# Expert results scaled at eviction and added into the residual by accumulating gathers

## The diff under test

GpSimd's gathers now add into X, and the weights act earlier, when a unit's result is evicted. For that each slot's weight is worked out once per layer: VectorE splits the weights into three bf16 parts, sixteen matmuls spread them over the slots, and VectorE adds the parts up again. A tile's second gather waits until its first has landed; `TURN_ORDER` keeps three tiles under way. The combine on VectorE is gone, both engines share the copies of the turned tiles, the first two weight chunks of the next layer are fetched when the last units but two and but one have done their gate and up products, and the loop over units is unrolled on ScalarE and VectorE. Blocks beyond the 24 units use weight buffer 2.

```diff
+        TURN_ORDER = [(0, 0), (1, 0), (2, 0)] + [at for t in range(T) for at in ((t, 1), (t + 3, 0)) if at[0] < T]
...
+                for c in range(2):
+                    sp.wait_ge(gu_done, UNITS - QUAD_UNITS + c + 1)
+                    with sp.If(l < DEPTH - 1):
+                        load_first(nc.s_assert_within(l + 1, 1, DEPTH - 1,
+                                                      skip_runtime_bounds_check_because="the branch has l + 1 < DEPTH"), c)
                 for i in range(QUAD_UNITS):
                     store_y(UNITS - QUAD_UNITS + i, unit_block(QUADS - 1, i), i)
...
-                for t in range(T):
-                    for k in range(2):
-                        pool.indirect_dma_start(
-                            out=back[t][k], out_offset=None, in_=ys_dram,
-                            in_offset=bass.IndirectOffsetOnAxis(ap=dest_i[:, k, t:t + 1], axis=0)
-                        ).then_inc(back_in[t], 16)
+                for t, k in TURN_ORDER:
+                    if k == 1:
+                        pool.wait_ge(back_in[t], 16)
+                    pool.indirect_dma_start(
+                        out=X[:, t, :], out_offset=None, in_=ys_dram,
+                        in_offset=bass.IndirectOffsetOnAxis(ap=dest_i[:, k, t:t + 1], axis=0),
+                        compute_op=ALU.add).then_inc(back_in[t], 16)
...
+                def weights_to_slots():
+
+                    pe.wait_ge(v2p, 9)
+                    for k in range(2):
+                        for t in range(T):
+                            m = pe.matmul(bank(7)[:, 0:3 * SLOT_ROWS].rearrange("p (i n) -> p i n", i=3),
+                                          row_hot_w[:, k, :, t], w_hot[:, k, :, :, t],
+                                          start=(k == 0 and t == 0), stop=(k == 1 and t == T - 1))
+                    m.then_inc(p2v, 1)
...
-                    act.activation(yb[:, s, 0:HALF], bank(6), ACT.Copy).then_inc(y_lo, 1)
+                    act.activation(yb[:, s, 0:HALF], bank(6), ACT.Copy, scale=scale).then_inc(y_lo, 1)
...
-                        act.wait_ge(back_used, t + 1)
+                        act.wait_ge(back_in[t], 32)
                         norm_tile(t, T + t + 1)
...
+                chain(dve.tensor_copy(w_parts[:, 0, :, :], wts[:, :, :]))
+                chain(dve.tensor_tensor(w_rest, wts[:, :, :], w_parts[:, 0, :, :], ALU.subtract))
+                chain(dve.tensor_copy(w_parts[:, 1, :, :], w_rest))
+                chain(dve.tensor_tensor(w_parts[:, 2, :, :], w_rest, w_parts[:, 1, :, :], ALU.subtract))
+                for k in range(2):
+                    chain(dve.tensor_tensor(blk_one, blk_of_slot, slot_at[:, 1:2, k * T:(k + 1) * T].to_broadcast([P, SLOT_ROWS, T]),
+                                            ALU.is_equal))
+                    chain(dve.tensor_tensor(w_hot[:, k, :, :, :], blk_one.unsqueeze(1).to_broadcast([P, 3, SLOT_ROWS, T]),
+                                            w_parts[:, :, k, :].unsqueeze(2).to_broadcast([P, 3, SLOT_ROWS, T]), ALU.mult))
+                chain(dve.tensor_copy(row_hot_w, row_hot))
+                dve.sem_inc(v2p, 1)
...
-                    dve.tensor_copy(yb[:, s, HALF:], bank(7)).then_inc(y_hi, 1)
+                    dve.tensor_scalar(yb[:, s, HALF:], bank(7), scale, None, ALU.mult).then_inc(y_hi, 1)
...
-                    for k in range(2):
-                        chain(dve.scalar_tensor_tensor(X[:, t, :], back[t][k], wts[:, k, t:t + 1],
-                                                       X[:, t, :], ALU.mult, ALU.add))
```

More of the change, by code:

```diff
@@ L251, in trunk @@
         back_in = [sem(f"back_in{t}") for t in range(T)]
-        back_used = sem("back_used")
+        slot_weights = sem("slot_weights")
         block = ctx.enter_context(nc.Block())
@@ L503, in trunk @@
         idx_cur = g(16740, 1, dt=I32)
+        w_cur = g(16741, 1)
+        slot_w = g(16928, SLOT_ROWS)
+        row_hot_w = g(12288, T * P, dt=BF16).rearrange("p (k n t) -> p k n t", k=2, n=P)
+        w_hot = g(2592, 3 * T * SLOT_ROWS, dt=BF16).rearrange("p (k i n t) -> p k i n t", k=2, i=3, n=SLOT_ROWS)
+        w_parts = g(3552, 3 * T, dt=BF16).rearrange("p (i k t) -> p i k t", i=3, k=2)
+        w_rest = g(3584, 2, T)
+        blk_one = g(3616, T * SLOT_ROWS // 2, dt=BF16).rearrange("p (n t) -> p n t", n=SLOT_ROWS)
         xg = g(4096, QUAD_UNITS, D)
@@ L510, in trunk, with weights_of @@
         UNIT_W = ((0,), (1,), (2, 3))
+        OVER_W = 2
         def gu_bank(s):
             return bank((2, 3, 5)[s])
+        def weights_of(block):
+            return slot_w[:, block:block + 1]
         def unit_block(q, i):
             return QUAD_SINGLES * q + i if i < QUAD_SINGLES else SINGLES + q
-        back = [(g(0, T // 2, D)[:, t, :] if t < T // 2 else g(12288, T // 2, D)[:, t - T // 2, :], YT[:, t, :])
-                for t in range(T)]
+        TURN_ORDER = [(0, 0), (1, 0), (2, 0)] + [at for t in range(T) for at in ((t, 1), (t + 3, 0)) if at[0] < T]
         @block.sync
@@ L529, in _, with load_first @@
                              x_in[0, 2 * i * P:(2 * i + 2) * P, :].rearrange("(t p) d -> p t d", p=P)).then_inc(x_in_sem[i], 16)
[L531 to L536, removed]
+            def load_first(l, c):
+                a, b = CHUNKS[c][0][0]
+                sp.dma_start(WR[:, c, :, 0:b - a], w_in[l, :, a:b].rearrange("(k p) n -> p k n", p=P)).then_inc(first_w, 16)
+            for c in range(2):
+                load_first(0, c)
             sp.dma_start(gains_dram[0:DEPTH, :], norm_mix).then_inc(gains_in, 16)
@@ L668, in _ @@
                         settled(sp, gu_done, u)
-                        load_gu(which, 0)
+                        load_gu(which, OVER_W)
                         settled(sp, dn_done, u)
-                        load_dn(which, 0)
+                        load_dn(which, OVER_W)
                         store_y(u, u, 0)
@@ L675, in _ @@
                     sp.wait_ge(y_out[s], 16 * QUADS)
-                with sp.If(l < DEPTH - 1):
-                    load_first(nc.s_assert_within(l + 1, 1, DEPTH - 1,
-                                                   skip_runtime_bounds_check_because="the branch has l + 1 < DEPTH"))
                 with sp.If(l > DEPTH - 2):
@@ L752, in _ @@
                 pool.wait_ge(idx_ready, 2)
+                pool.wait_ge(slot_weights, 1)
                 n_over = pool.value_load(over_i[0:1, 0:1], min_val=0, max_val=OVER)
@@ L758, in _ @@
                         pool.tensor_copy(idx_cur, idx_i[:, bass.ds(u, 1)]).then_inc(over_idx, 1)
-                        settled(pool, over_idx, j + 1)
+                        pool.tensor_copy(w_cur, slot_w[:, bass.ds(u, 1)]).then_inc(over_idx, 1)
+                        settled(pool, over_idx, j * 2 + 2)
                         pool.indirect_dma_start(
@@ L1298, in quad_of @@
                             turn_x_hi(u + 1, nx)
+                        if first and i == 0:
+                            weights_to_slots()
                         if finish:
@@ L1314, in _ @@
                         turn_x_hi(j + UNITS, 0)
-                        gate_up(j + UNITS, UNIT_W[0], 0, j + (QUADS + 1))
+                        gate_up(j + UNITS, (OVER_W,), 0, j + (QUADS + 1))
                         turn_a(j + UNITS, 0)
-                        down(j + UNITS, UNIT_W[0], 0, j + (QUADS + 1))
+                        down(j + UNITS, (OVER_W,), 0, j + (QUADS + 1))
                 barrier(pe, PHASE["experts"])
@@ L1365, in take_tile @@
                     take(copy_to(HT[:, b:b + 4, t * P:(t + 1) * P]))
[L1367 to L1371, removed]
             tr = Ring()
@@ L1683, in gate, with take_y @@
                     act.activation(sg[:, s, :], gu_bank(s)[:, 0:FF], ACT.Silu).then_inc(gate_done, 1)
-                def take_y(u, s, n):
+                def take_y(u, s, n, scale):
                     act.wait_ge(dn_done, u + 1)
                     wait_later(act, y_out[s], n * 16)
-                    act.activation(yb[:, s, 0:HALF], bank(6), ACT.Copy).then_inc(y_lo, 1)
+                    act.activation(yb[:, s, 0:HALF], bank(6), ACT.Copy, scale=scale).then_inc(y_lo, 1)
                 take_x(0, 0)
@@ L1697, in quad_of @@
                             take_x(u + 1, nx)
+                        if first and i == 1:
+                            act.wait_ge(slot_weights, 1)
                         if not (first and i == 0):
[L1699 to L1706, removed]
+                            before_q = q if i else q - 1
+                            take_y(u - 1, before_, before_q, weights_of(unit_block(before_q, before_)))
+                for q in range(QUADS):
+                    quad_of(q, first=(q == 0), last=(q == QUADS - 1))
+                take_y(UNITS - 1, QUAD_UNITS - 1, QUADS - 1, weights_of(unit_block(QUADS - 1, QUAD_UNITS - 1)))
                 act.wait_ge(idx_ready, 2)
@@ L1714, in _ @@
                         gate(j + UNITS, 0)
```

(65 more changed lines are left out.)

## The computation

```python
# slot_tok, slot_w: which token a slot of an expert's block holds, and its weight
xs = h[slot_tok].reshape(n_blocks, MOE_BLOCK, d)
ys = lax.map(expert_block, (xs, block_e)).reshape(n_slots, d)   # SwiGLU of one expert per block
y_ffn = segment_sum(ys * slot_w[:, None], slot_tok, num_segments=t)
x = x + y_ffn          # then the RMSNorm of the next layer, or the final one
```

## Where the time went without the edit

| what | before |
|---|---|
| median of three runs | 2563.99 us (2562.85 to 2568.65) |
| profiled execution | 2559.61 us, span 2557.8 us |
| TensorE busy | 2312.9 us (90%) |
| VectorE busy | 1205.5 us (47%) |
| ScalarE busy | 896.1 us (35%) |
| GpSimd busy | 176.9 us (7%) |
| chain that ended last | TensorE 62%, VectorE 13%, DMA 8% |

### Profiler output for the unedited kernel

The page is one execution under the profiler, slowest core; times in us unless marked ns, Lnnn a source line. Parts: engine busy times, 40 slices in busy tenths (PEclk is TensorE's granted clock), DMA queues, the critical chain, the costliest instruction groups (busy, mean ns, idle before and its releaser), DMA issues.

```text
span 2557.8 us, 29586 instructions
## 1 busy us (share of the span) xinstructions
PE 2312.9 (90%) x10142; PEld 1285.4 (50%) x10142; DVE 1205.5 (47%) x2666; ACT 896.1 (35%) x1842; POOL 176.9 (7%) x355
## 2 busy tenths in 40 slices
PE   5999989788999999999589998997989999899993
PEld 3476434555665554444246654445656655444442
DVE  4435288876663341111333445788766623311115
ACT  2122278864552111111222313797645511111113
POOL 0000032000000000000200000410000000000002
PEclk9999999899999989999799999998999999899996
DMA  6110001220100059999710001014010010799995
GB/s 255 28 52 27 33 14 43 80 63 1 50 1 28 33 216 371 422 423 422 297 43 30 33 27 37 14 52 129 2 50 1 1 36 33 302 408 422 422 414 214
DMA packets 101106, 353.79 MB, mean 138 GB/s; under 512 B 20246, under 2 KB 39660, under 8 KB 76396
## 3 DMA queue, kind: packets, MB, share of 16 engines
q1 hardware_dynamic: 89456, 310.15, 31.2%
q0 software_dynamic: 11520, 41.95, 4.3%
HBM read 296.03 MB, written 55.91 MB: 138 GB/s over the span
## 4 chain that ended last, share of the span: by engine, by line
PE 62%; DVE 13%; issue 8%; DMA 8%; ACT 6%; POOL 1%; SPq 1%; PEldq 1%; PEld 1%; DVEq 0%; ACTq 0%; POOLq 0%
PE bank L802 10%; PE bank L1259 9%; PE bank L1152 9%; DMA w_ring<-in_expert_w_up 7%; PE bank L882 6%; PE bank L791 6%; PE bank L805 5%; PE bank L1280 4%; PE bank L914 4%; ACT group_arena L1540 3%; DVE group_arena L2006 2%; DVE residual L2385 1%; PE bank L1169 1%; PE bank L1214 1%; DVE group_arena L1781 1%
## 5 line engine op out<-in xcount | busy, mean ns | idle before, releaser
L802 PE MATMUL bank<-w_ring,normed_cols 128*128 128x260 f32 (+4 forms) x1280 | 436.9, 494 | 10.7 <-ACT heads_cols L1565 8.9
L802 PEld LDWEIGHTS bank<-w_ring,normed_cols 128*128 128x128 f32 x1280 | 239.4, 193 | 180.1 <-issue 153.4
L805 PE MATMUL bank<-normed_cols,w_ring 128*128 128x512 f32 x640 | 281.1, 599 | 7.1 <-ACT group_arena L1442 6.2
L791 PE MATMUL bank<-ident,group_arena 128*128 128x128 f32 (+1 forms) x1200 | 183.4, 295 | 113.6 <-DVE group_arena L1781 91.2
L1259 PE MATMUL bank<-w_ring,group_arena 128*128 128x512 f32 x512 | 227.5, 597 | 7.5 <-DMA w_ring<-in_expert_w_up 4.0
L1152 PE MATMUL bank<-w_ring,heads_cols 128*128 128x512 f32 x512 | 225.5, 595 | 2.0 <-DVEq L261 2.0
L791 PEld LDWEIGHTS bank<-ident,group_arena 128*128 128x128 f32 (+1 forms) x1200 | 146.7, 150 | 158.3 <-issue 80.4
L805 PEld LDWEIGHTS bank<-normed_cols,w_ring 128*128 128x128 f32 x640 | 122.0, 193 | 158.7 <-issue 150.8
L882 PE MATMUL bank<-group_arena 96*128 96x512 f32 (+7 forms) x384 | 155.8, 510 | 25.1 <-ACTq L1430 13.1
L1280 PE MATMUL bank<-heads_cols,group_arena 128*64 128x512 f32 (+1 forms) x512 | 173.8, 596 | 2.8 <-DVE group_arena L2344 2.8
L2344 DVE COPY group_arena<-bank 128x256 f32<-128x256 f32 x48 | 20.3, 424 | 320.9 <-PE bank L1267 320.9
(11 more groups left out here) (351 smaller groups left out, 3024.7 us busy)
## 6 DMA issues: line engine op xcount, KB each, us to landing
heads_cols<-in_expert_w_down SPq DMA_DIRECT2D x64, 1024.0 KB, 13.3
w_ring<-in_expert_w_gate SPq DMA_DIRECT2D x32, 1024.0 KB, 17.0
w_ring<-in_expert_w_up SPq DMA_DIRECT2D x32, 1024.0 KB, 19.1
normed_cols<-in_expert_w_gate SPq DMA_DIRECT2D x32, 1024.0 KB, 14.7
normed_cols<-in_expert_w_up SPq DMA_DIRECT2D x32, 1024.0 KB, 16.7
expert_rows<-group_arena SPq DMA_DIRECT2D x48, 512.0 KB, 13.5
w_ring<-in_w_in SPq DMA_DIRECT2D x6, 2048.0 KB, 9.0
expert_rows<-heads_cols SPq DMA_DIRECT2D x1, 8192.0 KB, 27.7
```

Of the source, the lines that this page charges most:

```text
L791: last = pe.transpose(bank(4 + r % 2)[0:rows, col:col + src.shape[0]], src, ident[0:src.shape[0], 0:src.shape[0]])
L802: m = pe.matmul(out[:, 0:width], HT[:, k, part * P:(part + 1) * P], w, start=(k == 0), stop=(k == K - 1))
L805: m = pe.matmul(out[0:width, :], w, HT[:, k, part * HALF:(part + 1) * HALF], start=(k == 0), stop=(k == K - 1))
```

## Timing with the edit

The edit cost 0.82% of the run time.

| what | before | after |
|---|---|---|
| median, four runs each | 2565.56 us (2562.85 to 2568.65) | 2590.34 us (2588.77 to 2593.26) |
| ratio | | 1.0082, 95% interval 1.0066 to 1.0099 |
| profiled execution | 2559.61 us, span 2557.8 us | 2588.89 us, span 2587.1 us |
| TensorE busy | 2312.9 us (90%) | 2328.5 us (90%) |
| VectorE busy | 1205.5 us (47%) | 1185.5 us (46%) |

The kernel became slower: by the ratio 0.82%, some 21 us, and by the two medians 24.8 us, which lies inside the interval. VectorE lost its weighted adds (its busy time fell by 20 us only, as it took on copies and the spreading of the weights), and the chain shows where the time went instead: from VectorE to DMA.

A forecast was written before the change was run, and what follows sets the result against it. The ends of both layers would go at the pace of accumulating gathers, sixteen taking about 42 us at twice the bytes. Losses of 3.6 us (layer 1), 4.4 us (layer 0) and 2 us (weights) gave 2574 us, range 2537 to 2602.

The forecast's parts named there:

- Layer 0's end: First gather until tile 4 is normed for TensorE's first product: 1288.6 against 1284.2, 4.4 us lost.
- the sum: Each layer's end: gather issue, 3.7 us to transfers, 31.5 (layer 0) or 42 us transfers, 3 norm; layer 1 another 3.7.
- Layer 1's end: First gather's issue at 2508.99 to the span's end: 2561.4 against 2557.8, 3.6 us lost.
- Spreading the weights: Ahead of the second unit: some 4 us of VectorE and short matmuls, mostly hidden; 2 us charged for both layers.
- Scaling at eviction: Where a unit's result is evicted: scaling by the weight costs what the copy did.
- The early fetch: First weights fetched early: fills a gap and frees the gathers, but they are not then what is waited for.
- The rival: Both layers' ends: accumulation free, gathers keep 399 GB/s; layer 1 some 17, layer 0 some 11 us earlier, 2537 us; faster 0.32.

## Afterwards

### Why the prediction was right in direction and too small

- **Main cause of the measured outcome: an accumulating gather keeps the DMA engines twice as long as a plain one, and the gathers became the path.** The prediction said that VectorE's weighted adds would fall away, that the stretch would go at the pace of the gathers, and that sixteen of them would take about 42 us and not 21. They took 44.1 and 43.4 us of the sixteen engines, against 22.5 and 23.4 us before, with the engines full at 202 GB/s where they had moved 399 before. With plain gathers in layer 1 alone, which leaves out the addition there and keeps everything else, they took 22.9 us, layer 1's end shrank from 56.2 to 37.7 us (45.9 before the change), and the kernel came back to 1.0010 of before (0.9994 to 1.0025) from 1.0082 (the two ratios are of two chips). Without the accumulation in both layers they took 23.8 and 23.9 us.
- That the engines' time doubles is shown; that it doubles because the residual is read beside the row was argued from the bytes, and no run shows the reason. For another transfer that adds, the ReduceScatter between cores, the Trainium skill, "Collectives: The Full Stack", section "The bandwidth ceiling: the fold count and why AG ≠ RS ≠ AR", says that it is slower than AllGather because the add needs two source reads, not because of the addition, and gives a measured ratio of 1.93. The 1.86 and 1.96 here are near it.
- **Layer 0's end** was sized at 4.4 us lost; it lost 4.9 (34.65 to 39.5 us from the last row's landing to the turn of tile 4). The mechanism and its size held. That the size came so close is in part luck, as two terms of the sum were off in opposite ways: the transfers start 2.0 us after the first gather's issue and not 3.7, which no row shows, and sixteen gathers took 44.1 us of the engines and not 42.
- **Layer 1's end** was sized at 3.6 us lost; it lost 10.3. The term that was too small is the 42 us of transfers in the sum from the first gather's issue to the last norm: it counted the gathers alone. The output stores of 4.2 MB, issued tile by tile behind the norms, use the same engines. While VectorE set the pace they fitted in; once the gathers filled the engines, the stores pushed them back. With the stores held until all tiles were normed, the last norm came after 49.15 us, 3.3 us over the 45.9 of before, close to the 3.6 of the sum; the stores then followed with 10.6 us of the engines, and the kernel's one run took 2589.77 us, 1.0067 of before.
- **Spreading the weights** was charged 2 us for both layers, "most hides behind the weight stream". It did not hide: the two layers' units took 2.1 and 4.2 us longer, and 3.15 to 4.1 us in the three kernels of the experiments. There was little to hide behind: in a stretch inside the units of the kernel before, 1140 to 1180 us, TensorE was busy 38.07 us of 40 with the DMA engines full. That the small matmuls, 3.7 us in place of a wait of 0.83 us, are what the units lost is read from the timeline; no run leaves them out.
- **Scaling at eviction** was to cost what the copy did. It took 750 ns instead of 692 on VectorE and 688 instead of 597 on ScalarE for half a unit's result; the chain shows 0.06 us of it at the end of a layer.
- **The turn into layer 1** was not in the sum. It lost 1.2 us: TensorE's first sixteen products took 8.51 us and not 7.32, at a granted clock of 0.50 over the 4 us in which they start (0.63 before).
- **The early fetch** of the first weights did clear the gathers of layer 0: other queues had 0.9% of the engines after (1256 to 1306 us), and 17.3% before (1249 to 1299 us). What this is worth in time was not tried by itself.
- **The rival**, accumulation for free and 2537 us, is ruled out by the plain gathers in layer 1. It had also counted on too much: with plain gathers layer 1's end was 8.2 us shorter than before, and not 17, with the output stores taking 10.6 us of the engines in the same stretch. Ruled out too is another rival, that the wait of a tile's second gather for its first sets the pace: the waits were kept there, and the time went all the same.

By stages the losses sum to 22.7 us, against 21 us by the ratio and 24.8 by the medians; the forecast had 10. The forecast range, 2537 to 2602 us, was wide enough to hold the rival as well, so that the time fell inside it says little; the stages say more.

### What to carry to other kernels

Moving an addition from a compute engine into a DMA pays only where the DMA engines have that time to spare: count engine time, here twice that of a plain gather, and add every other transfer that runs in the stretch, stores included. When the limit moves from one resource to another, redo the list of who uses the new one, since users that cost nothing before now stand in the queue. Small work inserted ahead of a stage whose engine is busy nearly all the time does not hide: here 3.7 us of small matmuls went with 2.1 to 4.2 us per layer.

### What the runs showed of the hardware

- GpSimd itself takes longer to issue an accumulating indirect gather: 1.54 us against 0.94 us. It did not set the pace here, as the engines were full.
- An unchanged stretch varied: the slot indices of layer 0 were copied at 945.9 us before and at 951.2 us after, and at 946.0, 951.7 and 945.7 us in the three experiments. Between 600 and 650 us, in unchanged code, the granted clock was 1.00 in the profile before and 0.89 in that after. A difference of two profiles has to be read stage by stage.
- TensorE's granted clock fell in some places right after the sixteen small matmuls. In layer 1 it was 0.57 from 2240 to 2244 us, and the second unit's products took 8.74 us instead of 7.05; in layer 0 it stayed at 1.00 in the same place. Over the four kernels that have these matmuls, two layers each, it fell in five of eight places (0.57 to 0.64 over 4 us, products of 8.42 to 8.74 us). The units of those five lost 3.6 to 4.2 us, and those of the other three 2.1 to 3.6 us. What makes the difference stays open.
